# Outer products and the gate's up product of a GLA and retention layer, contracted over 128 rows instead of 16

## What was changed

Three kinds of tile get all 128 rows in the matmul: the masked keys KM, the ninth block of the values VS (the samples), and the gate's pair WGU and GDT. GpSimd fills them with zeros once, near the start, and a new semaphore holds the first writers and readers until this is done. The load of WGU moves behind the zeros, to the place ahead of the load of the down weight. VectorE and ScalarE still write the 16 rows that they wrote.

```diff
-                        lh = KM[g % 2][0:16, x * 128:(x + 1) * 128]
-                        ins = pe.matmul(ps[7][:, x * 256:(x + 1) * 256], lhsT=lh, rhs=VS[kb][0:16, 8, :], start=True, stop=True)
+                        lh = KM[g % 2][:, x * 128:(x + 1) * 128]
+                        ins = pe.matmul(ps[7][:, x * 256:(x + 1) * 256], lhsT=lh, rhs=VS[kb][:, 8, :], start=True, stop=True)
...
+                w.wait_ge(pads_ready, 1)
                 emptied_of(("GD", it[2]))
-                pe.matmul(begin(it)[:, 0:t1 - t0], lhsT=WGU[0:16, it[1] * 128:(it[1] + 1) * 128], rhs=GDT[0:16, t0:t1], start=True, stop=True).then_inc(gemm_done, 1)
+                pe.matmul(begin(it)[:, 0:t1 - t0], lhsT=WGU[:, it[1] * 128:(it[1] + 1) * 128], rhs=GDT[:, t0:t1], start=True, stop=True).then_inc(gemm_done, 1)
...
             if key == ("GD",):
+                pool.memset(GDT, 0.0)
+                for buf in VS:
+                    pool.memset(buf[:, 8, :], 0.0)
+                for buf in KM:
+                    pool.memset(buf, 0.0)
+                pool.memset(WGU, 0.0).then_inc(pads_ready, 1)
+                w.wait_ge(pads_ready, 1)
                 w.wait_ge(xn_ready, 6)
+                pool.dma_start(out=WGU[0:16, :], in_=w_gup).then_inc(wgu_in, 16)
             if key == ("Q", 0):
                 w.wait_ge(x_in[0], 32)
-                pool.dma_start(out=WGU[0:16, :], in_=w_gup).then_inc(wgu_in, 16)
```

More of the change, by code:

```diff
@@ L490, in build_program @@
     emptied = [sem("emptied%d" % i) for i in range(8)]
-    consts_ready = sem("consts_ready")
+    consts_ready = sem("consts_ready"); pads_ready = sem("pads_ready")
     x_rstd = sem("x_rstd"); xn_ready = sem("xn_ready")
@@ L920, in _ @@
                         w.wait_ge(outer_done, g0[k - 1])
+                    if t == 16:
+                        w.wait_ge(pads_ready, 1)
                     dst = VS[k % 2][0:n, t - 8, :]
```

## The computation

```python
GLA_GATE_RANK = 16
...
glog = jax.nn.log_sigmoid((gdown @ w_gla_gate_up + b_gla_gate).astype(f32)) / GLA_GATE_NORM
...
# per block of positions; for a sample the block has one position
kd = ki * jnp.exp(Glast - G)
S_new = jnp.exp(Glast)[:, :, 0, :, None] * S + jnp.einsum('bhcd,bhce->bhde', kd, vi)
```

## The kernel as it stood

| what | value |
|---|---|
| time, median of 2 executions (lowest to highest) | 2293.74 us (2286.17 to 2301.31) |
| the profiled execution | 2301.38 us, span 2299.8 us on core 3 |
| spans of the 8 cores | 2277.0 to 2299.8 us |
| cores 0, 1, 4, 5 | 2277.0 to 2284.5 us, granted clock 0.990 to 0.992 |
| cores 2, 3, 6, 7 | 2297.0 to 2299.8 us, granted clock 0.979 to 0.981 |
| PE busy | 2206.5 us (96%), 15452 matmuls |
| chain that ended last, by engine | PE 88%, DMA 5%, DVE 4% |
| L685, outer products, 16x256 | 192 matmuls in 96 pairs, first start 159.7 us, last 906.6 us |
| L729, gate's up product, 16x512 and 16x346 | 20 matmuls, 532.5 to 799.2 us; one of 512 columns starts at 532.54 us and the matmul after it at 532.85 us |
| GpSimd's issue of the gate's weight / of the down weight | at 35.16 us / at 57.29 us |

### Profiler output for the unedited kernel

How to read it: one execution, slowest core, us unless ns; L and a number is a source line. 1 busy time by engine, 2 the same in 40 slices (tenths; PEclk the granted TensorE clock), 3 DMA queues, 4 the chain that set the end, 5 groups by cost and what they waited for, 6 DMA issues and landing times.

```text
span 2299.8 us, 40885 instructions; the slowest of 8 cores (2277.0 to 2299.8 us)
## 1 busy us (share of the span) xinstructions
PE 2206.5 (96%) x15452; PEld 1466.7 (64%) x15452; DVE 782.4 (34%) x1726; ACT 555.6 (24%) x1264; POOL 79.5 (3%) x154
## 2 busy tenths in 40 slices
PE   3999999999999999999999999999999999999997
PEld 3755666667567666666666656666666666666655
DVE  3824537365343343422223451122112211221137
ACT  3422232336345444311111221000000000000045
POOL 0000000000000000000000000000000000000000
PEclk9997899999999999999999999999999999999998
DMA  8553444444524434444546334344434333543354
GB/s 222 191 83 106 99 109 111 120 117 132 120 77 108 93 81 97 86 84 101 111 94 137 74 56 77 58 79 79 77 59 88 74 74 57 96 78 74 56 101 149
DMA packets 87119, 223.38 MB, mean 97 GB/s; under 512 B 6384, under 2 KB 63488, under 8 KB 72832
## 3 DMA queue, kind: packets, MB, share of 16 engines
q0 software_dynamic: 21488, 132.21, 32.3%
q1 hardware_dynamic: 65440, 88.56, 12.1%
HBM read 317.69 MB, written 35.26 MB: 153 GB/s over the span
## 4 chain that ended last, share of the span: by engine, by line
PE 88%; DMA 5%; DVE 4%; issue 1%; ACT 1%; SPq 0%; DVEq 0%; ACTq 0%
PE ps L555 52%; PE ps L760 18%; PE ps L578 8%; PE ps L747 5%; DMA rs<-arena 3%; DMA arena<-xo 2%; PE ps L685 1%; PE ps L695 1%; DVE arena L1327 1%; DVE arena L1071 1%; DVE arena L1061 1%; DMA arena<-sr 0%; PE ps L625 0%; PE ps L674 0%; PE ps L643 0%
## 5 line engine op out<-in xcount | busy, mean ns | idle before, releaser
L555 PE MATMUL ps<-arena 128*128 128x346 bf16 (+2 forms) x8144 | 1271.1, 316 | 2.2 <-DVE arena L1327 1.4
L555 PEld LDWEIGHTS ps<-arena 128*128 128x128 bf16 x8144 | 793.8, 98 | 432.7 <-issue 19.7
L760 PE MATMUL ps<-arena 128*128 128x346 bf16 (+4 forms) x2880 | 425.6, 310 | 5.6 <-DVE arena L1348 3.9
L760 PEld LDWEIGHTS ps<-arena 128*128 128x128 bf16 x2880 | 280.0, 98 | 152.1 <-issue 8.7
L578 PE MATMUL ps<-arena 128*128 128x256 bf16 (+1 forms) x2176 | 269.9, 280 | 0.0
L1348 DVE TENSOR_TENSOR arena<-arena,ps 128x348 bf16<-128x348 f32 (+1 forms) x132 | 68.0, 516 | 537.3 <-PE ps L555 537.3
L1034 ACT ACTIVATE arena<-ps 128x348 f32<-128x348 f32 (+1 forms) x132 | 60.7, 460 | 783.7 <-PE ps L555 783.7
L578 PEld LDWEIGHTS ps<-arena 128*128 128x128 bf16 (+1 forms) x2176 | 210.0, 100 | 41.9 <-issue 13.4
L1309 DVE TENSOR_TENSOR arena<-arena,ps 128x346 f32<-128x346 f32 (+4 forms) x240 | 123.7, 515 | 255.1 <-PE ps L760 255.1
L747 PE MATMUL ps<-arena 128*128 128x346 bf16 (+1 forms) x768 | 118.9, 310 | 1.5 <-DVE arena L1166 1.5
L1301 DVE TENSOR_TENSOR arena<-ps,arena 128x346 f32<-128x346 f32 (+1 forms) x96 | 49.9, 520 | 204.3 <-PE ps L747 200.8
(11 more groups left out here) (110 smaller groups left out, 1170.1 us busy)
## 6 DMA issues: line engine op xcount, KB each, us to landing
arena<-w_rec POOLq DMA_DIRECT2D x28, 1024.0 KB, 10.2
arena<-w_fd POOLq DMA_DIRECT2D x32, 704.0 KB, 7.4
arena<-w_fg POOLq DMA_DIRECT2D x20, 1024.0 KB, 9.5
arena<-w_fu POOLq DMA_DIRECT2D x20, 1024.0 KB, 12.1
arena<-sr SPq DMA_DIRECT2D x64, 256.0 KB, 3.1
rs<-arena SPq DMA_DIRECT2D x64, 256.0 KB, 3.2
arena<-w_ma POOLq DMA_DIRECT2D x16, 1024.0 KB, 10.5
arena<-xoT SPq DMA_DIRECT2D x16, 520.0 KB, 10.3
```

The costliest lines, as they stand in the source:

```text
L555: ins = pe.matmul(o, lhsT=wv[:, kt, c0:c0 + m], rhs=h[:, kt, :], start=kt == 0, stop=kt == KT - 1)
L760: ins = pe.matmul(o, lhsT=wv[:, kt, (nt % 2) * 128:(nt % 2) * 128 + 128], rhs=MT[:, kt, t0:t1], start=kt == 0, stop=kt == nk - 1)
```

## A guess before measuring

The prediction took PE to bound the kernel where the change acts. Passages saved at the outer products (8 and 3 us) and gate products (about 4 us) summed to 15 us: 2294 - 15 = 2279 us, range 2265 to 2293 us.

## Measured

The kernel needs nearly the same time, 0.36% less.

| | before | changed |
|---|---|---|
| median of all executions | 2303.2 us (42) | 2295.13 us (43) |
| ratio, 95% interval | | 0.9964, 0.9948 to 0.9981 |
| profiled execution, span of the slowest core | 2299.8 us | 2293.6 us |

The gain is 0.36%, or 2303.2 x 0.0036 = 8.3 us (4.4 to 12.0 us by the interval). It is real, and little more than half of the 15 us that were forecast. The time itself, 2295.13 us, lies 2 us above the forecast's range (2265 to 2293 us). Two things put it there: the kernel before has its median at 2303.2 us and not at the 2293.74 us of its first two executions, and the gain is smaller. The medians are over all executions; some of them ran longer at a lower granted clock on one die or both (up to 2700 us), and the ratio leaves those out.

A forecast was written before the change was run, and what follows sets the result against it.

The forecast's parts named there:

- the weights come late at a passage: At changes of the array's shape: each costs about 0.10 us, because the next weights aren't loaded under the matmul before.
- no gain from streaming: In the products made full: streaming alone gives no gain, since 256 columns are streamed as before.
- which passages go: 80 outer-product pairs lose one passage (8 us), 16 lose two (3 us), 20 gate products up to two (about 4 us).
- the start costs nothing: Zeros written while GpSimd waits for the start, and the moved small load, needed only at 532 us: nothing.
- that what TensorE saves comes off the end in full: PE, busy 135.4 of 140 us and 194.2 of 200 us, bounds the kernel; its 15 us come off the end.
- the level that the time was counted from: The kernel before was taken at 2294 us; its stretch at clock 0.80 widens the range some 12 us either way.
- a longer stretch at the lower clock: Between 160 and 300 us: full-row products lengthen it by more than the passages give back, ending near 2302 us.

## Review

### Why the prediction was right about the passages and wrong about the time

**The main cause.** The gain comes from changes of shape that TensorE no longer makes. Each passage between a full matmul and one of 16 rows or 16 columns costs about 0.095 us in which the next matmul can't start; the change takes 141 of 369 such passages away, 13.1 us of TensorE's time, and about 8.3 us of it arrives at the end (ratio 0.9964, interval 0.9948 to 0.9981). Three runs show that it is the shape, and not the zeros, the early fills or the moved load. With the outer products alone at 128 rows the kernel had a ratio of 0.9967. With everything of the change in place, zeros, early fills and moved load too, but 32 rows instead of 128, it had 1.0002. With the neighbouring product widened from 16 to 128 columns as well, 186 passages more went and the ratio fell to 0.9930. The Trainium skill says in "TensorEngine Tiling (Array Packing)", section "Key Properties", that changing the tiling mode drains TensorE. The traces agree with it in that the wait of 0.10 us stands at each change of shape and not between neighbours of one shape; they show the wait and not the drain itself.

**Right: the weights come late at a passage.** The forecast said that a passage costs what it does because the next weights aren't loaded under the matmul before. At the passages the load starts 2 to 4 ns ahead of its matmul, elsewhere some 108 ns; with 128 rows the load of the outer product moved back under the matmul before it (323.67 us, its matmul at 323.72 us).

**Right, nearly: no gain from streaming.** The forecast said that 256 streamed columns cost the same over 16 or 128 rows. A pair of outer products takes 0.32 us to the following product of 16 columns in both kernels, and 0.22 us where that product has 128 columns. Only between the two matmuls of a pair 128 rows are some 10 ns faster (starts 0.110 us apart instead of 0.119), about 1 us over the 96 pairs, which the forecast put at nothing.

**Right: which passages go.** The forecast counted 80 steps with one passage fewer, 16 with two, and up to 40 at the gate products, at most 152 in all, at about 0.10 us. By the traces it was 141 at 0.093 us. The outer products gave 110 of them, against 112 forecast, and the gate products 31. These gave 2.9 us instead of the 4 us put down for them, as some stand right behind a product of 16 columns, whose exit stays: with the gate product alone changed the ratio was 0.9997.

**Right: the start costs nothing.** The fills and the moved small load neither cost nor gained; the run with 32 rows has them all and stood at 1.0002 (0.9990 to 1.0014).

**Wrong: that what TensorE saves comes off the end in full.** This is the step that failed. The forecast took 135.4 of 140 us busy as a sign that every saved microsecond counts, and put 15 us to the end. In fact the order of the work is fixed, and the chains of VectorE and ScalarE between TensorE's steps don't get shorter. When TensorE comes to a step sooner, it waits longer there. With the transfers of the sample states cut to an eighth in both kernels, to take that influence away, 13.1 us of passages became 9.0 us of the stretch; stalls before the outer products grew from 4.0 to 5.5 us, before the transposes of the keys (L633) from 16.4 to 17.5 us, and before the products of keys and values of the positions ahead (L625) from 2.7 to 3.5 us. In the full kernels the average stalls before the outer products grew from 8.3 to 10.1 us. With the queries' product widened to 128 columns as well, 30.7 us of passages were gone (34.6 to 3.9 us), and the time fell by 16.5 us (2285.1 to 2268.6 us), a little over half. Whether the later passages are worth less than the first can't be told: the steps at the end have intervals of about 4 us to each side.

**Open: the share of the transfers.** The kernel before gains 0.49% when the transfers of the sample states are cut to an eighth, so they do hold TensorE up. Whether they swallow part of this change's gain as well isn't settled: the step is 8.7 to 9.2 us with the cut and 8.3 us without it, the latter with an interval of 4.4 to 12.0. With the queries' product widened as well they may: VectorE's waits for the states' loads in the retention units average 27.1 us there, 18.5 us in the changed kernel and 16.7 us in the kernel before.

**Wrong: the level that the time was counted from.** The forecast subtracted from 2293.74 us, the median of two executions, and took the stretch at a granted clock of 0.80 as a spread of 12 us either way. In fact most executions have such a pair of cores (28 of the 35 of the changed kernel that the ratio uses), and the median of 42 of the kernel before is 2303.2 us. Of the 16 us by which 2295.13 lies above the forecast of 2279, 9.5 us are this level (2303.2 - 2293.74), and 6.7 us are the gain that didn't come (15 - 8.3): 1.9 us of it are passages that were put down and weren't there (15 - 13.1), 4.8 us didn't reach the end (13.1 - 8.3). Either alone would have left the time inside the range, at 2285 us (2293.74 - 8.3) or at 2288 us (2303.2 - 15). The two first executions, 15 us apart, and the spans of the cores, 2277.0 to 2284.5 and 2297.0 to 2299.8 us, had shown that there are two levels and not one with a spread.

**Not seen: a longer stretch at the lower clock.** The strongest way to a slower kernel was said to be that full rows would lengthen this stretch. On core 3 the granted clock is 0.80 between 160 and 300 us before and 0.81 after, and 0.99 between 300 and 500 us in both; it is back to full between 310 and 320 us in both.

### What to carry to other kernels

In a stream of full matmuls like this one, a matmul of 16 rows or 16 columns costs its columns and two passages of about 0.1 us besides, one in, one out. Filling it up to 128 rows and 128 columns with zeros or unused columns cost nothing here, as it streams the same columns, but it pays only if the whole way is gone: up to 32 rows brought nothing, and a neighbour of 16 columns keeps its two passages. In a kernel with fixed interleaving, count such savings by what waits around them: here about half to 70% arrived, though TensorE was 96% busy. And look at the spans of single cores before you count from a median of two.

### What the runs showed of the hardware that had not been expected

- A matmul over 32 rows pays the same passage as one over 16: 0.20 us from the pair before it to it, against 0.11 us for 128 rows. One of 16 columns pays as much as one of 16 rows: 0.31 us for a pair, against 0.22.
- From 16 rows straight to 16 columns is one passage (0.32 us for the pair ahead), not two. So making one of two small neighbours full removes one passage of three.
- At a passage the weight load starts with its matmul (2 to 4 ns ahead), between full neighbours some 108 ns ahead of it.
- The stretch at a granted clock of 0.81 falls on pairs of cores. In the profiled execution of the kernel before it was on cores 2, 3, 6 and 7, in that of the changed kernel on 2 to 5. Core 0 of the kernel before, on the same die as core 3 (0.80), has a granted clock of 0.98 between 160 and 300 us:

```profile
160.00:300.00 140.00, 131.68 (x984) 88.42 (x982) 63.81 (x154) 46.63 (x105) 2.65 (x5) 0.98 0.54 126
```

It has 984 matmuls there, and core 3 at its clock of 0.80 only 842. With the sample states' transfers cut, cores 0 and 1 of the kernel before ran at 1.00 between 160 and 300 us, and core 0 at 0.81 between 920 and 1060 us: the stretch is not bound to one place of the program.
